# Residual loads and y stores moved from SyncE's queue to GpSimd's queue

### What is the reference?

```python
proj = rmsnorm(x, norm_mix) @ w_in                      # u, gate, q, k, v
mix = concat([rmsnorm(y_lru, g_lru), rmsnorm(y_attn, g_attn)]) @ w_out
x = x + mix                                             # x here is the residual block
x = x + (silu(xn2 @ w_gate) * (xn2 @ w_up)) @ w_down    # xn2 = rmsnorm(x, norm_ffn)
y = rmsnorm(x, norm_final)                              # the y block
```

### What was edited?

The four residual loads and four y stores of a subchunk are issued by GpSimd instead of SyncE. GpSimd issues them where its program takes the roots: the first two residual blocks at the start of AC, each y store ahead of the next block's root, the third and fourth residual block behind the stores of y blocks 0 and 1. In the sample subchunk the store of y block b of subchunk 15 stands directly behind its root, and r2 (L1700) behind all four. SyncE's queue keeps weights, x and values. VectorE gets a wait at f = 13 in GU, for the last two y stores, whose buffers lie under hmid.

```diff
--- before.py
+++ after.py
@@ -476,40 +476,10 @@
             out = ring[:, slot_of(n, k), :, :] if k < 64 else ring[:, slot_of(n, k), :, :].rearrange("p a b -> p (a b)").rearrange("p (a b) -> p a b", b=512)
             sp.dma_start(out=out, in_=src).then_inc(*ring_in[slot_of(n, k)].on(n, k))
 
-        def sp_res(sp, n, blk):
-            bs, nb, NT = tokens(n)
-            if blk >= 2:
-                sp.wait_ge(*dve_mix.at(n, "x1", blk - 2, 1, 0))
-            elif n == 8:
-                sp.wait_ge(*pe_proj.at(8, "v", 3))
-            else:
-                sp.wait_ge(*pe_ffn.at(n - 1, "d", 21))
-            src = x_smp[0:16, :] if n == SMP else xs[n * SUB + blk:(n + 1) * SUB:4, :]
-            sp.dma_start(out=xres[blk % 2][0:bs], in_=src).then_inc(*xres_in[blk % 2].on(n, blk))
-
-        def sp_y(sp, n, blk):
-            bs, nb, NT = tokens(n)
-            dst = o_ys[0:16, :] if n == SMP else o_y[(n - 8) * SUB + blk:(n - 7) * SUB:4, :]
-            sp.wait_ge(*dve_ffn.at(n, "y", blk))
-            sp.dma_start(out=dst, in_=y_st[blk % 2][0:bs]).then_inc(*y_out[blk % 2].on(n, blk))
-
         def sp_AC(sp, n):
             if n < SMP:
                 for k in range(20):
                     sp_tile(sp, n, k)
-                    if k == 7:
-                        sp_res(sp, n, 0)
-                        sp_res(sp, n, 1)
-                    if n > 8 and k in (8, 9, 11, 13):
-                        sp_y(sp, n - 1, (8, 9, 11, 13).index(k))
-                    if k == 10:
-                        sp_res(sp, n, 2)
-                    if k == 12:
-                        sp_res(sp, n, 3)
-            else:
-                sp_res(sp, n, 0)
-                for blk in range(4):
-                    sp_y(sp, n - 1, blk)
 
         def sp_GU(sp, n):
             if n == 7:
@@ -571,7 +541,6 @@
                 sp_AC(sp, n)
                 sp_GU(sp, n)
                 sp_DB(sp, n)
-            sp_y(sp, SMP, 0)
             sp.wait_ge(*dve_smp.at("o2"))
             sp.dma_start(out=o_lrus[:, :], in_=o2[0:4]).then_inc(*lru_out.on(0))
             sp.wait_ge(*dve_smp.at("o4"))
@@ -1459,6 +1428,9 @@
                 if n >= 8:
                     b0 = P(n) + 2 * (f % 2)
                     dve.wait_ge(*act_ffn.at(n, "sg", f))
+                    if f == 13 and n > 8:
+                        dve.wait_ge(*y_out[0].at(n - 1, 2))
+                        dve.wait_ge(*y_out[1].at(n - 1, 3))
                     dve.wait_ge(*pe_ffn.at(n, "u", f))
                     dve.tensor_tensor(out=hmid[:, f, 0:NT], in0=sg[f % 2][:, 0:NT], in1=bank(b0 + 1)[:, 0:NT], op=ALU.mult).then_inc(*dve_ffn.on(n, "h", f))
                 if n + 1 <= SMP:
@@ -1690,20 +1662,46 @@
                     pool.wait_ge(*dve_proj.at(n, "valid", j))
                     pool.dma_start(out=Vscr[row:row + 128, :], in_=V1[:, (4 * n + j) % 5, :]).then_inc(*v_out[j].on(n))
 
+        def pool_res(pool, n, blk):
+            bs, nb, NT = tokens(n)
+            if blk >= 2:
+                pool.wait_ge(*dve_mix.at(n, "x1", blk - 2, 1, 0))
+            elif n == 8:
+                pool.wait_ge(*pe_proj.at(8, "v", 3))
+            else:
+                pool.wait_ge(*pe_ffn.at(n - 1, "d", 21))
+            src = x_smp[0:16, :] if n == SMP else xs[n * SUB + blk:(n + 1) * SUB:4, :]
+            pool.dma_start(out=xres[blk % 2][0:bs], in_=src).then_inc(*xres_in[blk % 2].on(n, blk))
+
+        def pool_out(pool, n, blk):
+            bs, nb, NT = tokens(n)
+            dst = o_ys[0:16, :] if n == SMP else o_y[(n - 8) * SUB + blk:(n - 7) * SUB:4, :]
+            pool.wait_ge(*dve_ffn.at(n, "y", blk))
+            pool.dma_start(out=dst, in_=y_st[blk % 2][0:bs]).then_inc(*y_out[blk % 2].on(n, blk))
+
         def pool_AC(pool, n):
             if n == SMP:
+                pool_res(pool, n, 0)
                 for blk in range(4):
                     pool_y(pool, n - 1, blk)
-            elif n > 8:
-                pool_y(pool, n - 1, 0)
+                    pool_out(pool, n - 1, blk)
+            else:
+                pool_res(pool, n, 0)
+                pool_res(pool, n, 1)
+                if n > 8:
+                    pool_y(pool, n - 1, 0)
             pool.wait_ge(*dve_mix.at(n, "ms"))
             pool.tensor_tensor(out=rstd_mix[:, 0:2 * tokens(n)[1]], in0=ms_mix[:, 0:2 * tokens(n)[1]], in1=mhalf[:, 0:2 * tokens(n)[1]], op=ALU.pow).then_inc(*pool_mix.on(n, "r2"))
             if n == SMP:
                 pool_m(pool, n, 0)
                 return
             for blk in range(4):
-                if n > 8 and blk < 3:
-                    pool_y(pool, n - 1, blk + 1)
+                if n > 8:
+                    pool_out(pool, n - 1, blk)
+                    if blk < 3:
+                        pool_y(pool, n - 1, blk + 1)
+                if blk < 2:
+                    pool_res(pool, n, blk + 2)
                 pool_m(pool, n, blk)
             if n + 1 == SMP:
                 pool_cache(pool, 0)
@@ -1797,6 +1795,7 @@
                 pool_GU(pool, n)
                 pool_DB(pool, n)
             pool_y(pool, SMP, 0)
+            pool_out(pool, SMP, 0)
             pool.wait_ge(*act_smp.at("o1"))
             pool.dma_start(out=o_convs[:, :], in_=o1[0:12]).then_inc(*conv_out.on(0))
             pool.wait_ge(*act_smp.at("o3"))
```

### What did one profiled run look like?

The page is one execution under the profiler, slowest core; times in us unless marked ns, Lnnn a source line. Parts: engine busy times, 40 slices in busy tenths (PEclk is TensorE's granted clock), DMA queues, the critical chain, the costliest instruction groups (busy, mean ns, idle before and its releaser), DMA issues.

```text
span 2483.8 us, 39400 instructions; the slowest of 8 cores (2468.0 to 2483.8 us)
## 1 busy us (share of the span) xinstructions
PE 1952.4 (79%) x12734; PEld 964.5 (39%) x12734; DVE 1183.4 (48%) x1823; ACT 978.8 (39%) x1471; POOL 499.0 (20%) x731
## 2 busy tenths in 40 slices
PE   0423746648998998999899889989988997698754
PEld 0111322324444444444444444444444444344432
DVE  1686757544434545543454555355444535622221
ACT  1555547354345235434523542443345235322120
POOL 3577754011000101100120111011101101211200
PEclk9755878857999999999999999999999999898766
DMA  6678894121552562455256335524642552465536
GB/s 129 180 221 234 231 251 136 43 86 52 182 145 77 182 184 81 137 187 144 82 170 212 86 124 195 174 56 142 231 122 94 190 164 64 151 212 167 174 101 216
DMA packets 173295, 373.18 MB, mean 150 GB/s; under 512 B 29382, under 2 KB 35398, under 8 KB 173098
## 3 DMA queue, kind: packets, MB, share of 16 engines
q1 hardware_dynamic: 142666, 282.96, 37.3%
q0 software_dynamic: 30432, 87.71, 12.3%
HBM read 324.79 MB, written 57.32 MB: 154 GB/s over the span
## 4 chain that ended last, share of the span: by engine, by line
PE 59%; ACT 11%; DVE 10%; issue 8%; DMA 6%; SPq 3%; POOL 2%; ACTq 0%; DVEq 0%; POOLq 0%
PE psum L820 24%; PE psum L844 9%; PE psum L659 8%; PE psum L770 5%; ACT mem_g L1195 4%; PE psum L651 4%; PE psum L733 3%; DMA mem_x<-xs 2%; DVE mem_w L1314 2%; PE psum L708 2%; DVE mem_g L1491 1%; DMA wg_s<-mem_r 1%; ACT mem_t L1055 1%; DMA mem_r<-wu_s 1%; DVE mem_g L1376 1%
## 5 line engine op out<-in xcount | busy, mean ns | idle before, releaser
L820 PE MATMUL psum<-mem_g,mem_r 128*128 128x512 bf16 (+1 forms) x3168 | 633.9, 356 | 21.5 <-DMA mem_r<-wg_s 11.0
L820 PEld LDWEIGHTS psum<-mem_g,mem_r 128*128 128x128 bf16 x3168 | 287.3, 99 | 349.8 <-issue 24.6
L844 PE MATMUL psum<-mem_r,mem_g 128*128 128x512 bf16 (+1 forms) x1452 | 370.3, 399 | 12.3 <-DVE xnT L1255 9.3
L1195 ACT ACTIVATE mem_g<-psum 128x1024 bf16<-128x1024 f32 x224 | 229.1, 1023 | 277.2 <-PE psum L708 213.9
L1463 DVE TENSOR_TENSOR mem_g<-mem_q,psum 128x512 bf16<-128x512 f32 (+1 forms) x198 | 124.6, 629 | 425.4 <-PE psum L820 424.2
L1158 ACT ACTIVATE mem_q<-psum 128x512 f32<-128x512 f32 (+1 forms) x198 | 109.1, 551 | 459.9 <-PE psum L820 433.8
L659 PE MATMUL psum<-xnT,mem_r 128*128 128x512 bf16 (+1 forms) x1024 | 207.8, 355 | 11.4 <-DVE mem_q L1268 10.7
L844 PEld LDWEIGHTS psum<-mem_r,mem_g 128*128 128x128 bf16 (+1 forms) x1452 | 139.1, 102 | 159.7 <-issue 43.1
L683 PE MATMUL psum<-mem_u,Wa_bd 128*128 128x512 bf16 x64 | 28.5, 446 | 172.4 <-ACT mem_u L1037 145.1
L733 PE MATMUL psum<-mem_g,mem_kv 128*128 128x128 bf16 x1280 | 110.7, 237 | 60.3 <-DVE mem_g L1491 38.0
L1491 DVE TENSOR_TENSOR mem_g<-mem_g,mxa 128x1024 bf16<-128x1024 bf16 x128 | 97.7, 769 | 123.2 <-ACT mem_g L1195 123.2
(11 more groups left out here) (189 smaller groups left out, 2631.1 us busy)
## 6 DMA issues: line engine op xcount, KB each, us to landing
mem_r<-wg_s SPq DMA_DIRECT2D x198, 256.0 KB, 4.0
mem_r<-wu_s SPq DMA_DIRECT2D x198, 256.0 KB, 3.8
mem_r<-wd_s SPq DMA_DIRECT2D x198, 256.0 KB, 2.7
mem_r<-wi_s SPq DMA_DIRECT2D x160, 256.0 KB, 3.4
mem_x<-xs SPq DMA_DIRECT2D x46, 512.0 KB, 4.4
mem_g<-xs SPq DMA_DIRECT2D x32, 512.0 KB, 5.1
o_y<-mem_g SPq DMA_DIRECT2D x32, 512.0 KB, 3.3
mem_q<-xs SPq DMA_DIRECT2D x18, 512.0 KB, 6.0
```

The source lines that it names most:

```text
L820: m = pe.matmul(bank(b0 + (w == "u"))[:, 0:NT], lhsT=ring[:, slot_of(n, k), kc, :], rhs=xn2T[:, kc, 0:NT], start=(kc == 0), stop=(kc == 7))
L844: m = pe.matmul(bank(Q(n) + blk)[0:bs, :], lhsT=hmid[:, f, blk * bs:(blk + 1) * bs], rhs=wd[:, (f % 2) * 512:(f % 2 + 1) * 512], start=(f ...
L1195: act.activation(out=E[g % 3], in_=bank(P(n), 2), func=AF.Exp, scale=0.125).then_inc(*act_att.on(m, "exp", g))
```

### What were the times without the change?

| what | value |
|---|---|
| time, median of 3 | 2488.07 us (2486.24 to 2492.13) |
| profiled execution, its time / span of the slowest core | 2485.36 us / 2483.8 us |
| busy: PE, DVE, ACT, POOL | 79%, 48%, 39%, 20% |
| chain that ended last: PE, DMA, SyncE's queue, POOL | 59%, 6%, 3%, 2% |
| SyncE's queue waiting at y stores, L493 | 182.9 us in 33 waits |
| residual load through SyncE, issue to landing, median | 5.1 us (512 KB, x32) |
| y store through SyncE, issue to landing, median | 3.3 us (512 KB, x32) |
| cache loads through GpSimd, issue to landing, median | 5.5 us and 5.6 us (256 KB) |

### What was expected?

TensorE was taken to bound the wide subchunks, where earlier weights give almost nothing; subchunk 15 sums to nothing and the sample subchunk to +2.5 us, making 2490.5 us, between 2484 and 2497.

### Faster or slower?

The kernel needs nearly the same time, 0.30% more.

The changed kernel is slower by 0.3%: the ratio to the kernel before is 1.0030, 95% interval 1.0017 to 1.0044, or about 7.5 us (4 to 11). The medians are 2498.08 us and, beside it, 2492.53 us; disturbed executions are in the medians and not in the ratio, and without them the changed kernel's median is 2496.07 us. The profiled execution took 2494.68 us.

The account below looks back on a forecast made before the run.

Parts of the forecast that it names:

- The wide subchunks: Wide subchunks, 1100 to 2200 us: TensorE's waits name no transfer, so weight tiles that come earlier are worth almost nothing.
- The y chain of the sample subchunk: Sample subchunk, serial norm, store and buffer reuse: GpSimd's four stores between norms delay r2 2 to 3 us; sum +2.5 us.
- Subchunk 15: Subchunk 15: first residual block later, costing about 0.3 us, against a residual wait of 0.42 us that goes; sum nothing.
- the wait of 0.42 us: Subchunk 15, fourth residual block: a residual wait before the change, which should go once GpSimd issues the loads.
- The other side: Sample subchunk: early weight tiles shorten it more than the y chain lengthens it, about 6 us, so 2482 us; faster 0.13.
- the early eight tiles: Sample subchunk: eight weight tiles, held until 2405 before, come early; with the ring never empty, about 6 us faster.
- the ring: Sample subchunk: a ring of eight weight tiles paces the stage after the early ones, so little of the delay returns.

### Why was the prediction wrong?

**The verdict and the range.** Forecast were 2490.5 us, 2.5 us more than the 2488.07 us of the kernel before, and "same" as the likeliest outcome (0.59), in a range up to 2497 us. The kernel came out 0.30% slower (0.17 to 0.44), about 7.5 us, at 2498.08 us beside 2492.53 us for the kernel before. The direction of the sum was right and its size was a third. The range was missed by 1 us, so the fault lies in the terms of the sum.

**The main cause.** The forecast 2.5 us came, as a net 2.3 us in the sample subchunk, though by luck. Two pieces that the sum did not have came on top: GpSimd's drain behind the last result, which was left out and grew from 6.9 to 9.5 us, and subchunk 15's mixing stage, which was put at nothing and took 1.8 us more in the profiled execution. Behind both stages stands that GpSimd works through its program in order: each y store puts between its roots a wait for VectorE's y, 0.6 us from that y's end to the issue, and 0.6 us of issue. With the y stores alone moved, the kernel took 1.0023 of the time before (1.0008 to 1.0038); with the residual loads alone, 1.0007 (0.9997 to 1.0017). The sample subchunk's mixing stage took 18.5 us before and 22.4 after; with its four stores alone put back it took 18.0 us. The drain became 9.2 us when 66 small loads were added to GpSimd's queue in the kernel before, with nothing moved.

**The wide subchunks.** The prediction said that TensorE waits for no transfer there, so that earlier weights are worth nothing. Nothing speaks against it: up to subchunk 15 the cores' mean moved by 0.8 us of 2131, about as much as two of the kernels with the same instructions there differ (0.9 us), so that a microsecond or two would not be seen.

**The y chain of the sample subchunk.** The mechanism was right, its size too small. The prediction had the second y 0.9 us later, the third 0.5 to 1, the root r2 behind the fourth store 2 to 3, and little given back: +2.5 us. As means over the cores the second y came 1.4 us later, the third 0.5, the fourth 1.9 and r2 4.5 us. The term that was mis-sized is the store between two roots. It was priced at the 0.54 us of an issue; the trace has 0.61 us from the y's end to the issue, 0.61 us of issue and 0.08 us to the next root, 1.3 us in all. Between the fourth root and r2, where before they followed each other, y and store together put 2.6 us. The stage lost 3.9 us. What came back was more than little: 1.6 us in the gate and up projections, since the first eight weight tiles were there when TensorE came for them. Net +2.3 us: the two errors nearly cancelled, and that this stage came out near the forecast is luck.

**Subchunk 15.** The prediction weighed a residual block that lands later (a loss of 0.3 us) against one that lands earlier (a gain of 0.4 us) and made it nothing. The first block did come late, VectorE waiting 0.7 to 3.0 us for it on seven of the eight cores; the wait of 0.42 us stood in the trace of one core of the eight. The step that failed is that it followed the residual blocks alone: the store of y block 1 moved behind the second norm's root, and ScalarE, which needs that store's buffer, waited 1.6 to 3.8 us for it, with the second norm's next square behind it. The stage took 39.5 us instead of 37.7 in the profiled execution, and 38.0 us in another kernel with the same instructions there. With the two squares exchanged on ScalarE it took 37.3 us, less than the kernel before.

**What was left out.** The prediction's sum ended with the last store. The span does not: GpSimd's drain comes behind it, and grew by 2.56 us, as much as the whole forecast. The row was in the trace of the kernel before, 6.9 us with nothing but semaphores behind it, and was not read; that it would grow with the transfers moved, no row of that trace shows.

**The other side.** The strongest way to a faster kernel was the early eight tiles, worth 6 us net. They gave 1.6 us: TensorE waited 2.05 us for the ninth tile on the slowest core, and from there the ring paced the stage again.

**What stays open.** In the profiled executions the stages named make 6.6 of the 7.8 us by which the mean span grew, and 5.1 us where subchunk 15 loses only 0.35; the rest lies in stretches whose means differ by up to 4 us between the kernels profiled. ScalarE's wait in subchunk 15 has a share of the later issue and a share of the residual block beside it: it was 1.4 to 2.7 us with the stores alone moved, 0.7 to 2.5 us with the loads alone, 0 to 0.9 us before; how they add up was not found. Why the drain grows in steps was not found either, nor whether it goes by the transfers or by GpSimd's instructions that issue them.

### What carries over to other kernels?

Before a transfer is moved to another engine's queue, write down what stands behind it in that engine's program, and what waits for its landing on a third engine: the median landing times of the two queues (4.8 and 5.1 us, 3.7 and 3.3 us) told little here, the order of the programs much more. Price the stages where the work is narrow: all that could be told from noise here lay there and at the end. Read what stands behind the last result in the span too, for it is on the path whatever the kernel does: here it was a third of the loss.

### What did the runs show of the hardware?

GpSimd's last drain grew with the number of transfers that GpSimd had issued in the whole program: 6.9 us with 310, 7.4 and 7.6 us with 343, 9.1 us with 372, 9.2 us with 376 of which 66 were tiny and over by 1000 us, 9.5 us with 376 of which these 66 were mostly of 512 KB; the same within 0.01 us on all eight cores. At 376 the tiny and the large ones are 0.3 us apart. SyncE's own, with over 900 transfers issued, took 7 ns. A store issued by GpSimd started 0.60 us behind the instruction that it waited for and held GpSimd for 0.61 us, where SyncE's started 0.07 us behind it; in the sample subchunk its buffer was free 3.9 us behind that instruction instead of 3.4, as means over the cores. The Trainium skill's page "DMA: Bandwidth & Descriptors", in its specifications, puts the first byte at about 1 us by GpSimd's path and 0.6 us by SyncE's. The rows here, from issue to landing, do not settle it: the medians of the y stores differ that way (3.7 us by GpSimd, 3.3 us by SyncE), those of the residual loads the other way (4.8 and 5.1 us).
